# Prompt attention by pairs of heads, the state-space layer pipelined by a quarter, and the indexer's prompt scores by pairs of heads on two row groups

### What is the reference?

```python
def s5_mixer(u, x0_re, x0_im, ...):
    # per group: abar, bb from lam, dt, b (complex)
    bu = einsum('btgn,gpn->btgp', uf, bb)
    bu[:, 0] += abar * x0
    xs = associative_scan(x[t] = abar * x[t-1] + bu[t], axis=1)
    y = einsum('btgp,gnp->btgn', xs_re, c_re) - einsum('btgp,gnp->btgn', xs_im, c_im)
    y = y + d_skip * uf
    z = gelu(y.reshape(b, t, 512))
    return z * sigmoid(z @ w_glu + b_glu), xs[:, -1]

def indexer_scores(qi, wi, ki):
    dots = einsum('bthd,bsd->bths', qi, ki) * 64 ** -0.5      # 8 heads, one key of 64
    return einsum('bths,bth->bts', relu(dots), wi)

def sparse_attend(q, k_sel, v_sel, valid):
    s = einsum('btkgd,btnkd->btkgn', q, k_sel) * 64 ** -0.5   # 2 key heads x 4 query heads
    pr = softmax(where(valid, s, -inf))
    return einsum('btkgn,btnkd->btkgd', pr, v_sel)            # 8 heads x 64

def ab_mixer(h, ...):
    u, q, k, v, qi, ki, wi = split(h @ w_in)
    # q, k: rms norm and rotary; qi, ki: rotary
    y_a, s_re, s_im = s5_mixer(u, ...)
    # prompt: each token keeps the 256 best scored of the earlier tokens
    y_b = attend(q, k, v, qi, ki, wi, pos)
    return concat([y_a, y_b]) @ w_out
```

### Which lines change?

In the state-space part `cap`, `ts` and `gs` become double buffers, and the response of quarter q+1 is made, on VectorE and TensorE, between the states and the outputs of quarter q, so that its DMAs run then. TensorE takes the two halves of the partitions in turn (rows 0 to 63, rows 64 to 127). In the indexer and in prompt attention the zero-padded queries go; a step takes two heads, whose 64-row operands lie in different halves of the partitions. In prompt attention the product with the values is turned round: `v` (128 x 64) is stationary, the transposed probabilities move, and the two heads write to the two halves of the output's partitions. Its result is the transposed output, so that the division by the row sums is by a broadcast of the reciprocals (a diagonal matrix times ones), and the transposes of the output go. The prompt products have one set of four PSUM banks for a pair, where two heads had two sets of two. The rows of `w_out` are loaded in the new order of heads, by one DMA more.

The state-space part:

```diff
     v.ws = m.at(WS, 2, 4, 128)
-    v.cap = m.at(CAP, 2, 4, 9, GN)
-    v.ts, v.gs = m.at(TS, 8, 128), m.at(GS, 8, 128)
+
+    v.cap = [m.at(CAP, 2, 4, 9, GN), raw[:, 1792:2944].rearrange("p (c j t n) -> p c j t n", c=2, j=4, t=9)]
+    v.ts = [m.at(TS, 8, 128), raw[:, 2944:3968].rearrange("p (g e) -> p g e", g=8)]
+    v.gs = [m.at(GS, 8, 128), m.rstd[:, 0:1024].rearrange("p (g e) -> p g e", g=8)]
...
+    def turn_input(q):
         pe.wait_ge(s["dve_bbp"], q + 1)
...
+    def drive(q):
         pe.wait_ge(s["act_ws"], q + 1)
...
+    def response(q):
+        pe.wait_ge(s["dve_cap"], q + 1)
+        for j in range(4):
+            for c in range(2):
+                for h in range(2):
                     rows = slice(64 * h, 64 * h + 64)
+                    last = pe.matmul(ps[0:GN, 3 + h, 128 * j:128 * j + 128], v.bb[rows, c, j],
+                                     v.cap[q % 2][rows, c, j, 0:8].rearrange("p t n -> p (t n)"), start=(c == 0), stop=(c == 1))
+        last.then_inc(s["pe_g"], 1)
+
+    def output(q, js):
+
+        pe.wait_ge(s["dve_sx"], q + 1)
+        pe.wait_ge(s["t_in"], 128 * (q + 1))
         if q:
             pe.wait_ge(s["act_y"], q)
+        cap, ts = v.cap[q % 2], v.ts[q % 2]
+        halves = [(h, slice(64 * h, 64 * h + 64)) for h in range(2)]
+        for j in js:
+            big = [ps[:, h, 128 * j:128 * j + 128] for h in range(2)]
+            small = [ps[32:32 + NB, 3 + h, 64 * j:64 * j + 64] for h in range(2)]
+            for h, rows in halves:
+                pe.matmul(big[h], v.ut[:, 8 * q + 2 * j + h], ts[:, 2 * j + h], start=True, stop=False)
+            for c in range(2):
+                for h, rows in halves:
+                    pe.matmul(big[h], v.sx[rows, c, j, 0:128], cap[rows, c, j, 1:9].rearrange("p t n -> p (t n)"),
+                              start=False, stop=(c == 1))
+            for h, rows in halves:
+                pe.matmul(small[h], v.uts[:, 8 * q + 2 * j + h], ts[:, 2 * j + h, 64:128], start=True, stop=False)
+            for c in range(2):
+                for h, rows in halves:
+                    last = pe.matmul(small[h], v.x0t[rows, c, 4 * q + j:128:16], cap[rows, c, j, 1:5].rearrange("p t n -> p (t n)"),
+                                     start=False, stop=(c == 1))
+        if js[-1] == 3:
+            last.then_inc(s["pe_y"], 1)
+
+    tensor_s5_output_rows(pe, m, s, v, 0)
+    turn_input(0)
+    drive(0)
+    response(0)
+    for q in range(NQ):
...
+            turn_input(q + 1)
+            drive(q + 1)
+        output(q, (0, 1))
+        if q + 1 < NQ:
+            response(q + 1)
+        output(q, (2, 3))
...
-    pad_queries(act, ch, m, s, QPAD, QI_SLOT, 2, 0)
...
+    inputs(0)
+    rotations(0)
+    outputs(0)
+    responses(0)
+    for q in range(NQ):
+        js = slice(4 * q, 4 * q + 4)
         dve.wait_ge(s["pe_w"], q + 1)
         w = [ps[:, 5 + c, :].rearrange("p (j e) -> p j e", j=4) for c in range(2)]
         cmul(dve, ch, v.z[:, 0], v.z[:, 1], w[0], w[1], v.rt[:, 0], v.rt[:, 1], t4, conj=True)
...
-        dve.wait_ge(s["pe_g"], q + 1)
-        if q:
-            dve.wait_ge(s["t_in"], 128 * q)
-        for h in range(2):
-            ch(dve.tensor_copy(v.gs[0:GN].rearrange("p (j h) e -> p h j e", h=2)[:, h], ps[0:GN, 3 + h, :].rearrange("p (j e) -> p j e", j=4)))
-        ch.mark(dve.tensor_tensor(v.gs[0:GN, :, 0:GN], v.gs[0:GN, :, 0:GN], skip, ALU.add), s["dve_gs"], q + 1)
-
-        cmul(dve, ch, v.sx[:, 0, :, 1:129], v.sx[:, 1, :, 1:129], v.z[:, 0], v.z[:, 1], v.rt[:, 0], v.rt[:, 1], t4,
-             last=(s["dve_sx"], q + 1))
...
+        if q + 1 < NQ:
+            inputs(q + 1)
...
+        ch.join()
+        if q:
+            dve.wait_ge(s["pe_y"], q)
+        cmul(dve, ch, v.sx[:, 0, :, 1:129], v.sx[:, 1, :, 1:129], v.z[:, 0], v.z[:, 1], v.rt[:, 0], v.rt[:, 1], t4,
+             last=(s["dve_sx"], q + 1))
+        if q + 1 < NQ:
+            rotations(q + 1)
+            outputs(q + 1)
...
+        if q + 1 < NQ:
+            responses(q + 1)
```

The indexer:

```diff
-QPAD = RELU + 2048
...
-def zero_padding(pool, m, s, places):
-    for x in places:
-        pool.memset(padded(m, x)[64:128, :, 0], 0.0).then_inc(s["pool_zeros"], 1)
-        pool.memset(padded(m, x)[0:64, :, 1], 0.0).then_inc(s["pool_zeros"], 1)
...
-    pe.wait_ge(s["pool_zeros"], 4)
-    for n in range(6 * NH):
-        i, h = 2 + n // NH, n % NH
+
+    for n in range(3 * NH):
+        i, j = 2 + n // 4, n % 4
         width = P * (i + 1)
-        if h == 0:
-            pe.wait_ge(s["act_qpad"], n // NH + 1)
         if n >= 2:
-            pe.wait_ge(s["act_ir"], n - 1)
+            pe.wait_ge(s["act_ir"], 2 * (n - 1))
         for c in range(0, width, 512):
             w = min(512, width - c)
-            last = pe.matmul(ps[:, 2 * (n % 2) + c // 512, 0:w], padded(m, QPAD + 1024 * (i % 2))[:, h // 2, h % 2],
-                             m.allT[:, KI_SLOT, c:c + w], start=True, stop=True)
+            for hh in range(2):
+                rows = slice(64 * hh, 64 * hh + 64)
+                last = pe.matmul(ps[:, 4 * (n % 2) + 2 * hh + c // 512, 0:w], m.allT[rows, QI_SLOT + j, i * P:(i + 1) * P],
+                                 m.allT[rows, KI_SLOT, c:c + w], start=True, stop=True)
         last.then_inc(s["pe_ir"], 1)
```

Prompt attention:

```diff
-PRB, PTB, YB = 5640, 7688, 9736
+PRB, PTB, PTB_ODD, DIAG, BCAST = 5640, 7688, 16096, 18144, 19168
...
-    v.p = [m.at(x, 1024) for x in (PRB, PRB + 1024, KTC)]
-    v.pt = m.at(PTB, 2, 8, P)
-    v.yb = m.at(YB, 512)
+    v.p = [[m.at(x + 1024 * hh, 1024) for hh in range(2)] for x in (PRB, KTC)]
+    v.pt = [m.at(x, 2, 8, P) for x in (PTB, PTB_ODD)]
+    v.diag, v.bcast = m.at(DIAG, NH, P), m.at(BCAST, 512)
...
+def half_turns():
+    at, turns = [0, 0], {}
+    for n in range(PAIRS):
+        blocks = n // 4 + 1
+        for hh in range(2):
+            parts = [(0, 0, 4), (1, 4, blocks - 4)] if blocks > 4 else [(hh, 0, blocks)]
+            turns[n, hh] = []
+            for bank, first, count in parts:
+                turns[n, hh].append((bank, first, count, at[bank]))
+                at[bank] += 1
+    return turns
+
+
+TURNS = half_turns()
...
+    def products(n):
+        i, g = n // 4, n % 4
+        if n:
+            pe.wait_ge(s["dve_s"], 2 * n)
+        for c in range(0, P * (i + 1), 512):
+            w = min(512, P * (i + 1) - c)
+            for hh in range(2):
+                rows = slice(64 * hh, 64 * hh + 64)
+                last = pe.matmul(ps[:, 2 * hh + c // 512, 0:w], m.allT[rows, Q_SLOT + g, i * P:(i + 1) * P],
+                                 m.allT[rows, K_SLOT, c:c + w], start=True, stop=True)
+        last.then_inc(s["pe_s"], 1)
+
+    def turn(n, hh):
+        pe.wait_ge(s["act_e"], 2 * n + hh + 1)
+        for bank, first, blocks, at in TURNS[n, hh]:
+            if at:
+                pe.wait_ge(s["dve_pt" if bank else "act_pt"], at)
+            for k in range(blocks):
+                last = pe.transpose(ps[:, 4 + bank, k * P:(k + 1) * P], v.p[n % 2][hh][:, (first + k) * P:(first + k + 1) * P], m.ident)
+        last.then_inc(s["pe_pt"], 1)
+
+    def broadcast(i):
+
+        pe.wait_ge(s["dve_dg"], i + 1)
+        if i:
+            pe.wait_ge(s["dve_o"], i)
+        for hh in range(2):
+            last = pe.matmul(ps[64 * hh:64 * hh + 64, 6 + (i + 1) % 2, :], m.all_ones[:, 0:64],
+                             v.diag[:, 4 * hh:4 * hh + 4].rearrange("p g r -> p (g r)"), start=True, stop=True)
+        last.then_inc(s["pe_bc"], 1)
+
+    def values(n):
+        i, g = n // 4, n % 4
+        if g == 0 and i:
+            pe.wait_ge(s["act_bc"], i)
+        for hh in range(2):
+            for bank, first, blocks, at in TURNS[n, hh]:
+                pe.wait_ge(s["dve_pt" if bank else "act_pt"], at + 1)
+        for k in range(i + 1):
+            for hh in range(2):
+                last = pe.matmul(ps[64 * hh:64 * hh + 64, 6 + i % 2, g * P:(g + 1) * P], m.v[:, k, 64 * hh:64 * hh + 64], v.pt[n % 2][:, hh, k],
+                                 start=(k == 0), stop=(k == i))
+        last.then_inc(s["pe_pv"], 1)
+
+    for n in range(PAIRS + 2):
+        if n < PAIRS:
+            products(n)
+        if 1 <= n <= PAIRS:
+            turn(n - 1, 0)
+        if n >= 2:
+            if n % 4 == 1:
+                broadcast(n // 4 - 1)
+            values(n - 2)
+        if 1 <= n <= PAIRS:
+            turn(n - 1, 1)
...
+    for n in range(PAIRS + 2):
+        for hh in range(2):
+            if 1 <= n <= PAIRS:
+                copy_turn(n - 1, hh)
...
+                ch.mark(act.activation(p, p, ACT.Exp, bias=v.nmx[:, k:k + 1], scale=SCALE, accum_out=v.rs[:, i % 2, 4 * hh + n % 4:4 * hh + n % 4 + 1]),
+                        s["act_e"], 2 * n + hh + 1)
+            if n % 4 == 1 and n > 1 and hh == 0:
+                i = n // 4 - 1
+                act.wait_ge(s["pe_bc"], i + 1)
+                if i:
+                    act.wait_ge(s["dve_o"], i)
```

(107 more changed lines are left out.)

188 lines of the change are left out of this document (48 added, 140 removed).

### What did one profiled run look like?

One profiled execution on the slowest core, in us unless ns is written; L12 is line 12 of the kernel. 1 busy time (PEld: TensorE's weight loads), 2 busy tenths in 40 slices (PEclk: granted clock), 3 DMA queues, 4 the chain that ended last, 5 costly groups with the idle time before them and its releaser, 6 DMA issues.

```text
span 2526.9 us, 25527 instructions
## 1 busy us (share of the span) xinstructions
PE 1978.4 (78%) x8405; PEld 1131.3 (45%) x8406; DVE 911.3 (36%) x2218; ACT 682.6 (27%) x1036; POOL 212.9 (8%) x245
## 2 busy tenths in 40 slices
PE   3599994758975525998779869999962678999994
PEld 1355553536431113776446444444432344444443
DVE  2401228571628896543322330000026950000004
ACT  1301221103626633542210222122224131222222
POOL 0000000000130010003410000000020001000002
PEclk9699995557995556998889879999975778999996
DMA  6200001001147730005730078963241027678416
GB/s 229 110 0 4 5 5 29 5 10 20 34 132 271 270 126 1 1 1 200 249 125 0 2 268 288 363 224 138 83 143 52 5 93 275 223 262 322 157 50 222
DMA packets 150635, 315.66 MB, mean 125 GB/s; under 512 B 29693, under 2 KB 96761, under 8 KB 144393
## 3 DMA queue, kind: packets, MB, share of 16 engines
q1 hardware_dynamic: 114241, 186.04, 21.3%
q0 software_dynamic: 27088, 94.87, 10.9%
q10 hardware_dynamic: 9216, 33.56, 3.2%
HBM read 365.69 MB, written 48.58 MB: 164 GB/s over the span
## 4 chain that ended last, share of the span: by engine, by line
PE 46%; DVE 11%; DMA 3%; ACT 3%; issue 2%; POOL 1%; DVEq 0%; ACTq 0%; SPq 0%; POOLq 0%
PE ps L1973 18%; PE ps L1983 9%; PE ps L1712 5%; PE ps L1959 2%; PE ps L1628 2%; PE ps L1608 2%; DMA arena<-y_rows,slots 1%; PE ps L1919 1%; PE ps L1651 1%; DVE arena L2401 1%; PE ps L1618 1%; DVE arena L2078 1%; DVE arena L1403 1%; DVE hT L564 1%; PE ps L1672 1%
## 5 line engine op out<-in xcount | busy, mean ns | idle before, releaser
L1973 PE MATMUL ps<-arena,hT 128*128 x1024 | 454.5, 597 | 3.3 <-ACT hT L2030 3.3
L1973 PEld LDWEIGHTS ps<-arena,hT 128*128 128x128 f32 x1024 | 191.1, 192 | 221.4 <-issue 221.4
L1983 PE MATMUL ps<-arena,hT 128*128 x512 | 230.5, 593 | 2.3 <-ACT arena L2043 2.3
L2176 DVE TENSOR_TENSOR hT<-hT,ps 128x256 f32<-128x256 f32 x64 | 27.0, 421 | 465.7 <-ACT hT L2037 465.7
L437 PE MATMUL ps<-arena,hT 128*128 128x512 f32 (+5 forms) x576 | 171.2, 458 | 1.2 <-ACT arena L522 1.2
L1983 PEld LDWEIGHTS ps<-arena,hT 128*128 128x128 f32 x512 | 92.4, 190 | 95.5 <-issue 95.5
L2259 POOL DMA_INDIRECT hT<-h_rows,tok_of x64 | 60.1, 939 | 887.4 <-PE ps L1959 571.7
L437 PEld LDWEIGHTS ps<-arena,hT 128*128 128x128 f32 (+1 forms) x576 | 93.0, 182 | 74.3 <-issue 69.3
L2037 ACT ACTIVATE hT<-ps 128x256 f32<-128x256 f32 x64 | 24.6, 385 | 374.6 <-PE ps L1973 374.6
L1712 PE MATMUL ps<-hT,arena 128*128 128x352 f32 x384 | 115.9, 465 | 1.8 <-DVE hT L1848 1.8
L1386 ACT ACTIVATE arena<-arena,ints 128x768 f32<-128x768 f32 (+2 forms) x96 | 99.1, 1033 | 58.8 <-DVE ints L1433 46.6
(11 more groups left out here) (443 smaller groups left out, 2784.8 us busy)
## 6 DMA issues: line engine op xcount, KB each, us to landing
arena<-in_w_gate_dram SPq DMA_DIRECT2D x64, 1024.0 KB
arena<-in_w_up_dram SPq DMA_DIRECT2D x64, 1024.0 KB
arena<-in_w_down_dram SPq DMA_DIRECT2D x64, 1024.0 KB
arena<-in_w_ada_dram SPq DMA_DIRECT2D x40, 1024.0 KB, 5.0
y_rows<-arena ACTq DMA_DIRECT2D x64, 512.0 KB, 4.1
arena<-in_w_ada_dram SPq DMA_DIRECT2D x4, 2048.0 KB, 23.5
h_rows<-arena SPq DMA_DIRECT2D x16, 512.0 KB, 2.9
arena<-in_w_in_dram SPq DMA_DIRECT2D x1, 5408.0 KB, 29.9
```

What stands on the lines that cost most here:

```text
L1973: last = pe.matmul(ps[:, 2 + k % 2, :], v.xt[:, k % 2, d], v.w[:, bass.ds(slot + d * 512, 512)], start=(d == 0), stop=(d == DT - 1))
L1983: last = pe.matmul(ps[:, 5 + c, :], v.hidt[:, k % 2, f], v.w[:, bass.ds(slot + (4096 + f * D + c * 512), 512)], start=(f == 0), stop=(f == 1))
```

### How fast was the old version?

| what | before |
|---|---|
| median of 3 runs | 2531.02 us |
| profiled execution, its own time | 2528.79 us |
| its span in the profile | 2526.9 us |
| busy TensorE, VectorE, ScalarE | 1978.4, 911.3, 682.6 us |
| mean granted TensorE clock | 0.848 |
| state-space part, 420 to 540 us: TensorE busy, VectorE busy, granted clock | 83.0 and 84.3 of 120 us, 0.50 to 0.59 |
| wait of TensorE for the DMAs into `ts` (line 816) | 51.4 us in 4 waits |
| indexer's prompt scores, 660 to 700 us: TensorE, VectorE, ScalarE busy, clock | 38.6, 28.5, 25.9 of 40 us, 1.00 |
| prompt attention, 1060 to 1100 us: TensorE, VectorE, ScalarE busy, clock | 39.6, 19.8, 22.6 of 40 us, 1.00 |
| products (line 1608) and transposes (line 1618) of prompt attention, TensorE busy | 83.7 (four shapes) and 45.5 us |
| product with the values (line 1628), TensorE busy | 76.8 us |

### What was expected?

Three stretches of layer 0, all on the path, were to be paced by VectorE's work or, in prompt attention, a pair's path: 40 + 12 + 40 = 92 us; 2531 - 92 = 2439, say 2442 us, range 2410 to 2480.

### What happened to the run time?

New time over old: 0.9597, so faster.

The changed kernel takes 2428.89 us (median; 2426.38 to 2430.85) against 2531.3 us for the kernel before in the same comparison: a ratio of 0.9597, 95% interval 0.958 to 0.9614, or 102.4 us less. The profiled executions have spans of 2526.9 and 2429.0 us, 97.9 us apart.

| stretch (from the first matmul of one stage to that of the next) | before, us | after, us | difference |
|---|---|---|---|
| state-space part | 198.8 | 158.0 | -40.8 |
| gate of the state-space part | 42.5 | 42.6 | +0.1 |
| indexer's prompt scores | 67.3 | 49.8 | -17.5 |
| indexer's scores of the new tokens, then selection | 271.5 | 271.6 | +0.1 |
| prompt attention | 190.6 | 142.4 | -48.2 |

What follows compares the result with a forecast made beforehand.

Steps and rivals of the forecast that it cites:

- State-space part: 40 us forecast: Layer 0, about 395 to 590 us: the loop becomes VectorE's, 32 to 33 us a quarter instead of 45.6; 40 us saved.
- the DMA waits go under VectorE's work: State-space part: the page's 51.4 us of DMA waits are hidden while VectorE works.
- The three handoffs: State-space part: three passages from one quarter to the next, each to save 13 us.
- The longer start: State-space part: a longer start, taken off the saving of the handoffs; no size of its own given.
- The stretch from the last drive to the end: State-space part, at the last outputs: about 5 us saved.
- Indexer: 12 us forecast: Indexer's prompt scores, about 620 to 704 us: TensorE's 70 us or so shrink to VectorE's 50; 12 us saved after clock loss.
- VectorE sets the pace at about 50 us: Indexer's prompt scores: a pair's products cost what one did, so VectorE's 1151 ns a head at tile 6 paces the stage.
- a drop of the clock: Indexer's prompt scores: the clock drops when TensorE is less dense and takes part of the gain back; no separate size given.
- Prompt attention: 40 us forecast: Prompt attention, about 973 to 1162 us: 140 us instead of 190; 40 us saved after clock losses.
- The path of a pair: Prompt attention, tile 6: products 1.7, two masked maxima 1.5 each, copy 0.6; about 5.3 us instead of 7.2.
- a loss of about 10 us for the clock in the small tiles: Prompt attention: clock losses in the small tiles, for which 40 us was taken with the stage at 140 instead of 190.
- The feared case: 64-row products run one after another (3.4 us), a pair 7.2 us or more, TensorE stalls behind output weights: 2545 us; slower 0.04.

### Why was the prediction right, and where it was not?

The change was forecast to save 92 us (2442 us, range 2410 to 2480) and saves 102.4 us. The sum came within 10.4 us of it; the mechanism was right for attention and the indexer and wrong for the state-space part, whose figure came out by luck.

**The main cause.** Matmuls of 64 rows, or of 64 columns, that stand in different halves of TensorE run at the same time, and the kernel before left that unused: its queries were padded to 128 rows, its product with the values had the transposed probabilities, 128 columns, as the stationary operand, and its state-space outputs took one half of the rows after the other. With the two heads' products both in one half of the rows, prompt attention took 181.1 us instead of 142.4; with the values of the two heads one after the other it took 160.4 (the product with the values is busy for 76.8 us before, 60.4 turned round without the overlap, and 40.4 with it); with the indexer's products in one half its stage took 111.1 us instead of 49.8. In the first and the last of these TensorE's clock was lower as well (0.88 for 0.93, and 0.50 for most of the stage for 0.97), so that their price is not the overlap alone. In the state-space part the alternation of the halves alone, in the kernel before, took 51.6 us off. The Trainium skill, TensorEngine Tiling (Array Packing), Key Properties, has that different tiles can execute weight loads and matmuls in parallel; by that rule the trace agrees, with 1.77 us for a pair's products of tile 6 against 3.27 us in one half.

**State-space part: 40 us forecast, 40.8 measured, for the wrong reason.** The prediction gave it to the new order, the response made a quarter ahead: DMAs of 51.4 us hidden under VectorE's work, and double buffers that end its wait. It gave the alternation of the two halves nothing. In the kernel before with the alternation alone, single buffers and old order kept, the stage took 147.2 us instead of 198.8, and the kernel 2479.51 instead of 2531.46. The outputs of a quarter fell from 21.6 to about 10 us, so that they ended before VectorE needed them. VectorE's waits of the kernel before, 20.4 us for the outputs and 19.9 us for the drive (TensorE's products that the states are made from), went altogether, and the last outputs are 11.3 us shorter; that is the 51.6 us. The new order without the alternation took 169.5 us; both together 158.0. So the two edits take much of the same idle time, and they do not add up. Put on top of the alternation the new order costs 10.8 us: VectorE now waits 12.3 us for a response that TensorE makes only just ahead of it.

The failed step is "the DMA waits go under VectorE's work". Most of the 51.4 us was no wait for DMAs: TensorE waits for the states and for the DMAs, and the profile puts the whole wait down to what came last. In the last quarter of the kernel before the states are done at 562.31 us, and the outputs begin 3.6 us later, not 14.3:

```profile
561.62 0.69 DVE L922 TENSOR_TENSOR arena<-arena 128x512 f32<-128x512 f32 x1
565.95 0.77 PE L816 MATMUL ps<-arena 128*128 128x128 f32 x2 [14.32 <-DMA arena<-arena]
```

In the other three it is 3.3 to 3.5 us, some 14 us in all four. And with the DMAs of the changed kernel held back until the states were done, so that the outputs began 7.4 us after them, the stage lost only 3.7 us.

The terms missed one by one and met in the sum. The three handoffs, from the drive of one quarter to that of the next, gave 31.4 us and not 39, since a quarter takes 35.0 us and not 32 to 33, for the wait for the response. (With the alternation alone a quarter took 32.3 us.) The longer start cost 6.4 us. The stretch from the last drive to the end gave 15.9 us where 5 were forecast, and 11.6 of them are outputs shortened by the alternation.

**What else the outputs had against them: the clock.** Before, between 430 and 450 us, TensorE was busy for all 20 us at a granted clock of 0.50 (1.2 GHz). The row has the stretch, its length, TensorE, weight loads, VectorE, ScalarE, GpSimd, the clock, the DMA share and GB/s:

```profile
430.00:450.00 20.00, 20.00 (x91) 13.47 (x91) 13.02 (x56) 0.00 (x0) 0.00 (x0) 0.50 0.00 0
```

With the alternation the clock rises inside the outputs, and the same eight records take 1.23 us and then 0.71. Overlap is the larger part of the gain on the outputs: at 1.2 GHz throughout, the first block of the alternation, 3.3 us, taken four times gives 13.3 us, 8.3 us less than 21.6; the clock gives the other 3 us down to 10.3. The clock also shortens the drive behind them, from 8.6 to 5.3 us in the first handoff. An estimate from these rows: at half clock VectorE would still wait 4 to 6 us for the drive at each of the three handoffs, so that about 34 of the 51.6 us are overlap and about 18 the clock. No run separates them. The prediction took the quarter's half clock as given.

**Indexer: 12 us forecast, 17.5 measured.** The step, that VectorE sets the pace at about 50 us, was right: TensorE's 61.2 us fall to 35.9, and VectorE is busy for 46.6 of 49.8 us. The term was too small because about 8 us were charged for a drop of the clock that did not come: it stayed at 0.97, as before. (The stage before was 67.3 us long and not 70, which took 2.7 us of the difference back.)

**Prompt attention: 40 us forecast, 48.2 measured.** The path of a pair was right: 1.8 us of products, two maxima with their small operations and a copy, 5.3 us forecast and 5.21 measured at tile 6. So was its sum, 140 us against 142.4, and that TensorE would be filled to nearly the same: it is busy for 130.7 us of the stage. With the values of the two heads one after the other, which lengthens TensorE's work alone, the stage took 18.0 us more. The term that was mis-sized is again a loss of about 10 us for the clock in the small tiles; over the stage it was 0.93 on both sides.

**What was missed: 6.8 us given back** in the attention of the new tokens, 139.3 to 146.1 us. The first twelve gathers of keys took 14.0 us to land instead of 8.9 (median), beside a load of `w_out` that had been split in two. With one load they landed in 8.9 us again, but the stretch stayed at 145.7 us and the kernel at 2431.29 us. The split does make these gathers late; it is not what keeps the stretch long. With the state-space outputs alone altered in the kernel before, the same stretch took 142.4 us, and in the changed kernel and its six variants it took 145.6 to 149.6 us, mostly without any edit of its own. So up to about 4 us of the 6.8 can be scatter from one kernel to the next. What the rest is stays open.

The feared case, that 64-row products run one after another, was priced at 3.4 us for the products of a pair at tile 6 and at 7.2 us or more for the whole pair. Forced in prompt attention, by taking both heads from one half of the rows, it measured 3.27 us and 6.7 us, and the kernel 2472.24 us. In the changed kernel it did not come.

### What carries over to other kernels?

Look in the trace for matmuls that use half of the rows or of the columns, and set neighbours in TensorE's queue into different halves before anything is pipelined: here a change of loop order alone, in one stage, was worth 51.6 us. Before you price a wait for a DMA, look when the other thing that the engine waits for was ready: here 3.3 to 3.6 us of 12 to 14 were the DMAs'. And a wait is worth only as much of it as comes through to the engine that sets the pace; take the gain from the waits of that engine, here VectorE's 20.4 and 19.9 us, and count it once when two edits end the same wait. Try each half of a double change alone: one of them may be taking back what the other gives.

### What was not expected of the hardware?

- Products with 64 rows, all in the same half, held TensorE at a granted clock of 0.50 while it was busy for 20.0 of 20.0 us, from 612 us to the end of the stage at about 702. The indexer's products padded to 128 rows, in the kernel before, ran at 1.00 with TensorE busy for 10.0 of 10 us, and in pairs in both halves at 1.00 with 7.56 of 10 us. The padding with zeros that the change takes out thus was not pure waste: with 64 rows and without the pairs the stage is 43.8 us slower than with padding. The Trainium skill, TensorE: Matmul & The Clock Gate, What's actually happening, says the clock is set by how busy the engine has been recently; by that rule 20.0 of 20.0 us should have run at 2.4 GHz, and here the measurement decides. Which property of the matmuls decides it instead was not tried. It is not the 64 rows in one half alone: in prompt attention with all products in one half the clock was 0.50 from 914 to 954 us and then 1.00 from 974 to 1074 us, with transposes and values of 128 rows between these products.
- The state-space outputs show something like it: 0.50 with TensorE wholly busy before, and with the alternation a clock that rises within the outputs of each quarter.
- A load of 2 MB split over two DMAs of 64 partitions each, beside gathers of keys, slowed these from 8.9 to 14.0 us to landing, for the same bytes loaded. It did so in each of five traces with the split load (13.8 to 14.2 us); in three with one load it was 8.9.
